# Layer 0's attention scores as three fp32r products, with the arena dealt anew

### What does this kernel compute?

```
q, k, v = split(h @ w_qkv)                          # latents and context
s_nb = q k^T * 64**-0.5 + bias[rpb]                  # MASK outside a window of 16 columns
s_cx = q k_ctx^T * 64**-0.5
p    = softmax(concat(s_nb, s_cx))
y    = (p_nb v + p_cx v_ctx) @ w_o
# context queries: plain attention over the context
```

### What does the change do?

q and k of layer 0 are stored as fp32r pairs (qh0, ql0, kh0, kl0), ScalarE writing the high and VectorE the low part, and scores are three products. The spreading of 1/sum to 64 columns (`wide`) goes from VectorE to ScalarE. The buffers are dealt anew in 110 KB instead of 102 KB; bias loads and some `ada` chunks move in SyncE's order, one `ada` product leaves the fill of the attention. Elsewhere a split, a scaling and a GpSimd load are reordered.

```diff
-        arena_size = 102 * 1024
+        arena_size = 110 * 1024
-        qT = at(0, "qT0", [P, KT, TT])
-        kT = at(16, "kT0", [P, KT, TT])
+        qh0, ql0, kh0, kl0 = (at(16 * i, name, [P, KT, TT], F32R) for i, name in enumerate(("qh0", "ql0", "kh0", "kl0")))
+        v0 = [at(kib, "v0", [P, 4, 512]) for kib in (96, 64)]
-        bias_t = at(48, "bias", [P, 3, 2, 6, 64])
-        xh0, xl0 = at(62, "xh0", [P, KT, TT], F32R), at(78, "xl0", [P, KT, TT], F32R)
+        bias_t = [at(kib, "bias", [P, 2, 6, 64]) for kib in (104, 107, 90)]
+        xh0, xl0 = at(64, "xh0", [P, KT, TT], F32R), at(80, "xl0", [P, KT, TT], F32R)
...
-        after = {0: [8], 2: [9, 10], 4: [11, 12], 6: [13, 14], 8: [15, 16], 10: [17, 18, 19]}
-        FILL = (17, 18, 19)
+        after = {2: [8, 9, 10], 4: [11, 12], 6: [13, 14], 8: [15, 16, 17], 10: [18, 19]}
+        FILL = (18, 19)
...
                     load_bias(0)
                     load_bias(1)
-                    sp.wait_ge(A.used, 7)
-                    load_bias(2)
                 elif (kind, x) == ("w", first_o0 + 3):
                     sp.wait_ge(A0.step, 2)
                     load_bias(3)
-                elif (kind, x) == ("w", 11):
-                    sp.wait_ge(A.used, 8)
-                    load_staged((17,))
+                elif (kind, x) == ("w", first_o0 + 1):
+                    sp.wait_ge(W.used, first_o0)
+                    load_bias(2)
...
         def qkv0_act():
...
-                if i < 4:
+                if i < 8:
                     act.wait_ge(W.used, c + 1)
                     for m in range(2):
-                        act.e.activation(qT[:, 2 * i + m, :], b[m][:, :], ACT.Copy, scale=0.125).then_inc(Q0.act, 1)
+                        act.e.activation((qh0, kh0)[i // 4][:, 2 * (i % 4) + m, :], b[m][:, :], ACT.Copy, scale=(0.125, 1.0)[i // 4]).then_inc(Q0.act, 1)
...
         def qkv0_dve():
...
-                        dve.e.tensor_copy(kT[:, 2 * (i - 4) + m, :], b[m][:, :]).then_inc(Q0.dve, 1)
+                        k = 2 * (i % 4) + m
+                        hi, lo = (t[:, k, :] for t in ((qh0, ql0), (kh0, kl0))[i // 4])
+                        dve.wait_ge(Q0.act, 2 * i + m + 1)
+                        dve.e.scalar_tensor_tensor(lo, b[m][:, :], (0.125, 1.0)[i // 4], hi.bitcast(F32), ALU.mult, ALU.subtract).then_inc(Q0.dve, 1)
...
         def attention_act(A_, extra, ahead, spread_act):
...
+                if spread_act:
+                    act.wait_ge(S.recip, b_.recip + 2 * j + 1)
+                    act.e.activation(A_.wide[:, g % 2, x:x + parts, :, :],
+                                     A_.sums[:, 2, at_:at_ + parts, :].unsqueeze(3).to_broadcast([P, parts, 2, 64]), ACT.Copy).then_inc(S.recip, 1)
+                act.wait_ge(S.turned, b_.turned + j + 1)
...
         def attention_dve(A_, first, middle, prep, spread_act):
...
             for i in range(A_.last):
+                if spread_act and 0 <= i - 2 < n:
+                    recip(i - 2)
...
-        SCORES0 = [0, 2, 6] + [4 if i % 2 else 2 for i in range(3, 24)]
+        SCORES0 = [2, 0, 6] + [4 if i % 2 else 2 for i in range(3, 24)]
...
-                for h in range(2):
-                    r = slice(64 * h, 64 * h + 64)
-                    if kind:
-                        last = mm(b[h][:, :], qT[r, p, w], kT[r, p, :], True, True)
-                    else:
-                        last = mm(b[h][:, (qt - 2) * T:(qt - 1) * T], qT[r, p, w], kT[r, p, T:TT], True, True)
+                o, keys = (slice(0, TT), slice(0, TT)) if kind else (slice((qt - 2) * T, (qt - 1) * T), slice(T, TT))
+                for n, (x, y) in enumerate(((qh0, kh0), (qh0, kl0), (ql0, kh0))):
+                    for h in range(2):
+                        r = slice(64 * h, 64 * h + 64)
+                        last = mm(b[h][:, o], x[r, p, w], y[r, p, keys], n == 0, n == 2)
...
         def attention0_pe():
             def ready(i):
                 if i == 0:
-                    pe.wait_ge(Q0.act, 11)
-                    pe.wait_ge(Q0.dve, 10)
+                    pe.wait_ge(Q0.dve, 18)
+                elif i == 1:
+                    pe.wait_ge(Q0.act, 19)
                 elif i == 2:
-                    pe.wait_ge(Q0.dve, 12)
+                    pe.wait_ge(Q0.dve, 20)
```

More of the change, by code:

```diff
@@ L131, in program @@
         stat = bank[7]
-        qT = at(0, "qT0", [P, KT, TT])
-        kT = at(16, "kT0", [P, KT, TT])
+        qh0, ql0, kh0, kl0 = (at(16 * i, name, [P, KT, TT], F32R) for i, name in enumerate(("qh0", "ql0", "kh0", "kl0")))
+        v0 = [at(kib, "v0", [P, 4, 512]) for kib in (96, 64)]
         vtok = at(32, "vtok0", [P, 4, D])
-        bias_t = at(48, "bias", [P, 3, 2, 6, 64])
-        xh0, xl0 = at(62, "xh0", [P, KT, TT], F32R), at(78, "xl0", [P, KT, TT], F32R)
+        bias_t = [at(kib, "bias", [P, 2, 6, 64]) for kib in (104, 107, 90)]
+        xh0, xl0 = at(64, "xh0", [P, KT, TT], F32R), at(80, "xl0", [P, KT, TT], F32R)
         vrow = at(48, "vrow", [P, 3, P])
-        pre = {kib: at(kib, f"pre{kib}", [P, 1, 2048]) for kib in (0, 8, 16, 24, 32, 40, 54, 62, 70, 78, 86, 94)}
+        pre = {kib: at(kib, f"pre{kib}", [P, 1, 2048]) for kib in (0, 8, 16, 24, 32, 40, 54, 62, 70, 72, 78, 86, 88, 96)}
         hn = at(32, "hn", [P, KT, TT])
         cz = rstd[:, :].rearrange("p (k n) -> p k n", k=KT)
-        pt0, rb0, wide0 = at(70, "pt0", [P, 2, 2, 4, T]), at(86, "rb0", [P, 2, T]), at(57, "wide0", [P, 2, 2, 2, 64])
+        pt0, rb0, wide0 = at(72, "pt0", [P, 2, 2, 4, T]), at(88, "rb0", [P, 2, T]), at(93, "wide0", [P, 2, 2, 2, 64])
         xh1, xl1 = at(0, "xh1", [P, KT, TT], F32R), at(16, "xl1", [P, KT, TT], F32R)
@@ L253, in program @@
         BORDERS = (((20, 21, 22, 23, 24, 25), (26,), (27, 28, 29)), ((32, 33, 34, 35, 36, 37), (38,), (39, 40, 41)), ((42, 43, 44), (45,), (46, 47)))
-        staged = {17: 94, 7: 94, 0: 0, 1: 8, 2: 16, 3: 24, 4: 70, 5: 86, 6: 54, 20: 54, 21: 62, 22: 70, 23: 78, 24: 32, 25: 40, 26: 86,
+        staged = {7: 96, 0: 0, 1: 8, 2: 16, 3: 24, 4: 72, 5: 88, 6: 54, 20: 54, 21: 62, 22: 70, 23: 78, 24: 32, 25: 40, 26: 86,
                   33: 54, 34: 62, 35: 70, 36: 78, 37: 32, 38: 40, 39: 86, 42: 86, 43: 40, 44: 0, 45: 8}
         lane, loaded = {}, [0] * 7
-        for first, last in ((0, 8), (17, 18), (20, 27), (33, 40), (42, 46)):
+        for first, last in ((0, 8), (20, 27), (33, 40), (42, 46)):
             for i, a in enumerate(sorted(x for x in staged if first <= x < last)):
@@ L794, in load_bias @@
                     src = bass.AP(rpb.tensor, (2 * g + q) * 465 + (5 - half) * 31 + 15 - 63, [[1, 64], [31, 6], [1, 64]])
-                    sp.e.dma_start(bias_t[64 * half:64 * half + 64, g % 3, q, :, :], src).then_inc((B.in0, B.in1, B.in2)[g % 3], 16)
+                    sp.e.dma_start(bias_t[g % 3][64 * half:64 * half + 64, q, :, :], src).then_inc((B.in0, B.in1, B.in2)[g % 3], 16)
         def bias_pool(g):
@@ L801, in bias_pool @@
             for half in range(2):
-                b = bias_t[64 * half:64 * half + 64, s, :, :, :].rearrange("p a b c -> p (a b) c")
+                b = bias_t[s][64 * half:64 * half + 64, :, :, :].rearrange("p a b c -> p (a b) c")
                 lo, hi = b[:, :, 16:64], b[:, :, 0:48]
@@ L862, in qkv0_pe @@
                 j = i - 2
-                pe.wait_ge(Q0.act, 2 * min(j + 1, 4))
-                pe.wait_ge(Q0.dve, 2 * max(j - 3, 0))
+                pe.wait_ge(Q0.dve, 2 * j + 2)
                 group_T([x[:, :] for x in b], [c], xh0, xl0, TT, nothing)
@@ L874, in v0_pe @@
                 if piece == 0 and g == 0:
-                    pe.wait_ge(Q0.dve, 6 if t < 2 else 8)
+                    pe.wait_ge(Q0.dve, 14 if t < 2 else 16)
                 elif piece == 0:
-                    pe.wait_ge(Q0.act, 9)
+                    pe.wait_ge(Q0.act, 17)
                     pe.wait_ge(C.vt, 2)
@@ L887, in v0_pe @@
                     last.then_inc(W.used, 1)
-                elif piece == 1:
+                elif piece == 1 and g == 0:
                     last.then_inc(X.tile, 1)
         def v0_tile(g, t, c, e):
-            if t < 3:
-                e.wait_ge(X.tile, KT + 3 * g + t + 1)
+            if g == 0 and t < 3:
+                e.wait_ge(X.tile, KT + t + 1)
             else:
                 e.wait_ge(W.used, c + 1)
-            return vtok[:, t, 512 * g:512 * g + 512], bank[VBANKS[g][t]][:, :]
+            return v0[g][:, t, :], bank[VBANKS[g][t]][:, :]
         def qkv0_act():
@@ L903, in qkv0_act @@
                     split_for(split_hi, c)
-                if 4 <= i < 8:
-                    continue
                 b = bank[0:2] if i % 2 == 0 else bank[2:4]
-                if i < 4:
+                if i < 8:
                     act.wait_ge(W.used, c + 1)
                     for m in range(2):
-                        act.e.activation(qT[:, 2 * i + m, :], b[m][:, :], ACT.Copy, scale=0.125).then_inc(Q0.act, 1)
```

(75 more changed lines are left out.)

### Where does the old version spend its time?

One profiled execution on the slowest core, in us unless ns is written; L12 is line 12 of the kernel. 1 busy time (PEld: TensorE's weight loads), 2 busy tenths in 40 slices (PEclk: granted clock), 3 DMA queues, 4 the chain that ended last, 5 costly groups with the idle time before them and its releaser, 6 DMA issues.

```text
span 1526.8 us, 21586 instructions
## 1 busy us (share of the span) xinstructions
PE 1511.9 (99%) x9039; PEld 1260.5 (83%) x9039; DVE 946.0 (62%) x1258; ACT 705.6 (46%) x978; POOL 75.4 (5%) x103
## 2 busy tenths in 40 slices
PE   8999999999999999999999999999999999999998
PEld 6778657778888888879778888899888899888887
DVE  6332696553424342476876767669789855779973
ACT  4411575342213222245765455545666546556553
POOL 0220041000000000000010000032000000000000
PEclk9999999999999999999999999999999999999999
DMA  9776424452532232453145555665565554565652
GB/s 359 266 197 203 121 33 168 162 194 86 190 111 83 88 106 90 164 188 111 56 166 184 176 192 176 212 206 189 185 198 170 195 190 156 176 198 175 194 191 83
DMA packets 244255, 251.37 MB, mean 165 GB/s; under 512 B 17229, under 2 KB 237744, under 8 KB 244160
## 3 DMA queue, kind: packets, MB, share of 16 engines
q1 hardware_dynamic: 242624, 247.48, 49.7%
q0 software_dynamic: 928, 1.87, 0.3%
q10 hardware_dynamic: 608, 0.66, 0.1%
HBM read 248.94 MB, written 1.05 MB: 164 GB/s over the span
## 4 chain that ended last, share of the span: by engine, by line
PE 88%; DVE 6%; ACT 4%; issue 1%; DMA 0%; SPq 0%; ACTq 0%; DVEq 0%
PE psum L394 85%; DVE wl L380 3%; ACT wh L373 3%; PE psum L995 3%; DMA vtok<-in_ctx 0%; DVE scr L1890 0%; ACT scr L1857 0%; PE psum L966 0%; DVE scr L1888 0%; DVE scr L1882 0%; ACT scr L2377 0%; DVE scr L576 0%; PE psum L563 0%; DVE scr L2390 0%; DVE sums L1093 0%
## 5 line engine op out<-in xcount | busy, mean ns | idle before, releaser
L380 DVE TENSOR_TENSOR wl<-raw,wh 128x2048 fp32r<-128x2048 f32 (+1 forms) x183 | 413.7, 2262 | 248.4 <-ACT wh L373 248.1
L373 ACT ACTIVATE wh<-raw 128x2048 fp32r<-128x2048 f32 (+1 forms) x183 | 344.1, 1883 | 328.5 <-PE psum L394 303.3
L394 PE MATMUL psum<-x,wh 128*128 128x512 f32 (+1 forms) x1520 | 461.0, 363 | 0.5 <-DVE wl L380 0.4
L394 PE MATMUL psum<-x,wl 128*128 128x256 f32 x1312 | 367.4, 280 | 0.0
L394 PEld LDWEIGHTS psum<-x,wh 128*128 128x128 f32 x1520 | 271.6, 188 | 48.6 <-issue 2.2
L394 PEld LDWEIGHTS psum<-x,wl 128*128 128x128 f32 x1312 | 248.3, 189 | 0.0
L394 PE MATMUL psum<-xh,wh 128*128 128x512 f32 (+1 forms) x624 | 240.6, 386 | 0.3 <-DVE xl L745 0.3
L394 PE MATMUL psum<-xl,wh 128*128 128x512 f32 (+1 forms) x624 | 236.9, 380 | 0.0
L394 PE MATMUL psum<-xh,wl 128*128 128x512 f32 (+1 forms) x624 | 236.9, 380 | 0.0
L394 PEld LDWEIGHTS psum<-xh,wh 128*128 128x128 f32 x624 | 118.1, 189 | 29.9 <-DVE xl L586 4.3
L394 PEld LDWEIGHTS psum<-xh,wl 128*128 128x128 f32 x624 | 118.1, 189 | 22.2
(11 more groups left out here) (289 smaller groups left out, 1991.8 us busy)
## 6 DMA issues: line engine op xcount, KB each, us to landing
raw<-in_ffn_w_in SPq DMA_DIRECT2D x44, 1024.0 KB, 5.0
pre<-in_ada_w SPq DMA_DIRECT2D x27, 1024.0 KB, 9.7
raw<-in_w_ffn_gate SPq DMA_DIRECT2D x22, 1024.0 KB, 5.1
raw<-in_w_ffn_up SPq DMA_DIRECT2D x22, 1024.0 KB, 5.1
raw<-in_ada_w SPq DMA_DIRECT2D x21, 1024.0 KB, 5.6
raw<-in_w_ffn_down SPq DMA_DIRECT2D x19, 1024.0 KB, 4.8
raw<-in_ffn_w_out SPq DMA_DIRECT2D x16, 1024.0 KB, 4.7
raw<-in_na_w_qkv SPq DMA_DIRECT2D x10, 1024.0 KB, 5.1
```

Of the source, the lines that this page charges most:

```text
L373: act.e.activation(wh[:, c % NSPL, 0:z], raw[:, p % NRAW, 0:z], ACT.Copy).then_inc(W.hi, 1)
L380: dve.e.tensor_tensor(wl[:, c % NSPL, 0:z], raw[:, p % NRAW, 0:z], wh[:, c % NSPL, 0:z].bitcast(F32), ALU.subtract).then_inc(W.lo, 1)
L394: return pe.e.matmul(o, l, r, start=start, stop=stop, skip_group_check=shared)
```

### How fast was the old version?

| what | value |
|---|---|
| time, median of 3 runs | 1529.16 us (1528.53 to 1529.97) |
| profiled execution: its time, its span | 1528.35 us, 1526.8 us |
| TensorE busy in the span | 1511.9 us (99%) |
| VectorE, ScalarE, GpSimd busy | 946.0, 705.6, 75.4 us |
| granted TensorE clock, mean | 0.999 |
| ScalarE, VectorE split of one chunk, mean | 1.88 us, 2.26 us |
| from 200 to 220 us, busy: PE, DVE, ACT | 20.00, 18.57, 15.20 us |
| attention 0: maximum, bias add, exponential of 512 columns | 0.69, 0.70, 0.71 us |
| copy of one v tile: VectorE, ScalarE | 0.69, 0.60 us |
| TensorE's waits after the first load, over the span | 3.7 us in all |

### What happened to the run time?

The kernel now needs 0.99% more time.

The changed kernel takes 1543.47 us (median of 5 runs, 1542.41 to 1544.3) against 1528.53 us for the kernel before (5 runs beside it). The ratio is 1.0099, with a 95% interval of 1.0088 to 1.0109: slower by about 15 us. The span of the profiled execution is 1541.1 us instead of 1526.8, so 14.3 us are to be found in the traces.

The account below looks back on a forecast made before the run. TensorE was taken to set the time in layer 0's attention. 1529.2 us plus 12.9 (12 for the new wait, 0.9 for an ada product) minus 3 saved gave about 1539, taken as 1538.5, range 1533 to 1543 us.

Parts of the forecast that it names:

- this wait: Start of layer 0's attention: SyncE waits for q, k and v before four bias transfers and chunk 13; 12 us more.
- chunk 13 lands after 4.8 us: Start of layer 0's attention: output weight chunk 13 lands 4.8 us after four issues of 0.63 us each, 7.3 us together.
- The rest of the chain: After chunk 13 lands: splits 1.9 and 2.3 us, v copies 1.3; first maximum near 14.3 us, first transposes near 17.5.
- Ahead of the wait: Before the attention's new wait: the ada product that left the fill is paid there, 0.9 us.
- The savings: Layer 0's attention: 2 us saved by fp32r scores; three reorderings elsewhere: 1 us at most.
- a burden on ScalarE: Layer 0's attention: ScalarE, busy 15 of every 20 us, also spreads 1/sum, which can give some savings back.
- The unit of halves: Layer 0's attention: the 8 units cut in halves should give little.
- a wide one: Layer 0's attention: a unit's scores go from 1.06 toward 0.90 us; up to 2.6 us less for 16 wide units.
- The other side: Start of attention: if v copies and softmax need not wait behind chunk 13, about 1526 us; not slower: chances 0.07 and 0.07.

### Why was the prediction right in its cause and wrong in its size?

**The cause.** The third bias buffer now overlaps xl0, an operand of the products for q, k and v. So SyncE waited for the end of these products before the third bias load, and output weight chunk 13 stood behind it in SyncE's order. ScalarE and VectorE split that chunk ahead of the last copies of v, and with these the softmax waited: TensorE stood idle for 15.0 us at one place. The forecast named this wait, and the runs show it as the main cause: with the wait moved behind chunk 13 the changed kernel took 1525.52 us instead of 1543.47, and with the wait alone put into the kernel before, that one took 1545.01 instead of 1527.7. The slowdown was forecast at about 10 us, to 1538.5; it was 15 us, and 1543.47 lies above the forecast's upper bound of 1543.

**The step that failed: chunk 13 lands after 4.8 us.** The forecast took for it the median of the four loads of this weight before, three of which had no bias transfers right ahead of them. This load is issued right behind four bias transfers of 96 KB each, in rows of 256 bytes, and landed after 10.67 us. With the four transfers behind it the same load landed after 5.16 us, and the kernel took 1534.19 us. So the term was short by 5.9 us, more than the forecast's whole error of 5.0. The figure was at hand in the trace of the kernel before, where the slowest of the four, the last, was issued right behind four bias transfers:

```profile
DMA to landing us min/median/max: 4.7/4.8/9.9
```

The Trainium skill, page "DMA: Bandwidth & Descriptors", section "Queues, rings and completion order", says that on each DMA engine the descriptors of a queue are consumed in the order of its ring; 10.67 us behind and 5.16 us ahead of the same transfers agree with it.

**The rest of the chain.** The forecast had 7.3 us to the landing, 1.9 and 2.3 us for the splits, 1.3 us for copies of v, then maximum and exponentials, 17.5 us to the first transposes. Less the 5.9 us, the measured 24.1 us leave 18.2, so the rest was right within 0.7 us. What the forecast left out is TensorE's clock: it fell to half while the engine idled and stayed there for the next work, so that two `ada` products took 3.6 us instead of 1.9. ScalarE had finished the exponentials at 192.3 us and the transposes started at 193.5, straight behind those products. At full clock the products would have ended before the exponentials, so about 1.1 us of the loss, as an estimate from these times, is the clock. The Trainium skill, page "TensorE: Matmul & The Clock Gate", Part 1, says that the gate's ratio follows how busy the array has been; the granted clock of 1.00 before the wait and 0.50 in it agrees.

**Ahead of the wait** 0.9 us was forecast, for an `ada` product that moved out of the fill. The start of the scores moved by 2.0 us: the same 0.9, another 0.9 for two waits on `ada` loads, and 0.2 of a later start. Those two waits don't come in every execution: with the code up to there unchanged, three traces of variants of the changed kernel show 0.9, 0.3 and 0 us of them.

**The savings.** Two us were forecast in the attention and 1 us at most elsewhere. Measured were 2.9 us between the first transposes and the output projection, and 1.8 us in two stretches of the second block: 0.7 between the even mixer's pooling product and the odd mixer, 1.1 from there to the last feed-forward. All four traces with the reorderings show these two steps within 0.1 us; the kernel before with the wait alone, which lacks them, shows 0.1 us lost and 0.4 us gained in the same stretches. So most of it goes with the reorderings, though none was tried by itself. The forecast counted the move of the spread of 1/sum only as a burden on ScalarE. It was worth more as a relief of VectorE. With the long wait out of the way and the spread left on VectorE, that stretch of the attention is 1.35 us shorter than before; with the spread on ScalarE it is 3.1 us shorter, and VectorE's busy time in 60 us of it falls from 56.6 to 51.5 us. The unit of halves, for which little was forecast, gained 0.17 us, a wide one 0.05 to 0.17.

**How the misses add up.** In the traces the delay from the first scores to the first transposes was 18.6 us instead of the forecast 12, and what lies ahead of it 2.0 instead of 0.9. Against that, the savings were 4.7 us instead of 3. Another 1.5 us came from a term that the forecast didn't have: the profiled execution of the kernel before has a fall of the clock near 700 us that the changed kernel's has not. The misses partly cancel: without the larger savings and this fall the forecast would have been further off.

**The other side.** The forecast gave, as the way to a kernel that isn't slower, 1526 us if nothing had to wait behind chunk 13. That condition was false in the change as it stands; in the kernel where it was made true, by the wait moved behind chunk 13, the time was 1525.52 us. That is 2.2 us below the kernel before, where about 3 were forecast. In its trace the first transposes come 2.3 us later than before, the attention gains 3.1 us and the two stretches of the second block 1.8, and 0.9 us is lost between 713 and 1038 us, where the cause stays open.

### What carries over to other kernels?

Before a buffer is put over another one, follow the wait of its load in the issuing engine's order: what stands behind it in that order is late as well, and what a split engine does behind that load in its own program is later still. Here a bias block that is first needed at the eighth of 24 units held up a weight chunk that is first needed after all of them, and through two engines' fixed order it held up the softmax for about 18 us. With that load moved one place back in the order, the changed kernel is 0.2% faster than the kernel before instead of 1% slower. Take a load's time from a row with the same neighbours in its queue, not from the median.

### What did the runs show of the hardware?

- A 1 MB load issued right behind four transfers of 96 KB in rows of 256 bytes took 10.67 us to land (10.79 in the kernel before with the wait alone), and 5.16 us when issued ahead of them. One issue of such a transfer holds SyncE's queue for 0.63 us.
- TensorE's clock went to 1.2 GHz within an idle of 15.0 us (granted clock 0.50 from 175 to 185 us), and also within one of 6.8 us (0.50 from 173 to 176 us). It was still at that level when the work began again: a score product took 0.80 us in both, and 0.50 later.
- Two heads' plain fp32 scores with 512 keys take 1.06 us, and three fp32r products for the same pair of heads 0.89 to 1.01 us; with 256 keys in two halves it is 1.07 against 0.90.
- A short fall of the clock with TensorE fully busy near 700 us (granted clock 0.89 from 694 to 698 us and 0.68 from 698 to 702) is in the profiled executions of the kernel before and of three variants of the changed one, and in neither of the two with the longest stall (15.0 and 16.0 us). It cost about 1.5 us. It isn't in every execution of the kernel before either: 8 of 21 had a mean granted clock of 1.000 and took 1526.8 us on average, the other 13 had 0.998 or 0.999 and took 1528.6. What brings it on was not tried, and whether the long stall keeps it away is open.
